# An expert loop whose matmul engine runs gate and up of the next expert before the down product of this one

## What was changed

TensorE's order becomes `gate_up(e+1)`, `hid_T(e)`, transposes of the rows of e+2, `down(e)`. ScalarE and VectorE follow: ScalarE takes the SiLU of e+1, copies the transposed rows of e+2, then copies out the product of e. The first and last experts are written out. The loops that issue weight loads (SyncE), gathers and scatters (GpSimd) are as before.

```diff
@@ -777,32 +777,55 @@
                                      wt[:, w0 + 8192 + j * D + u * 512:w0 + 8192 + j * D + (u + 1) * 512], start=(j == 0), stop=(j == 3))
                     ins.then_inc(s, 1)
 
-                def expert(i, q, last):
+                def enter(i, q):
+
                     e = 2 * i + q
                     pe.wait_ge(s_gtc.h, s_gtc.at(l, e + 1))
                     pe.wait_ge(s_wgu[q].h, s_wgu[q].at(l, 32 * i + 32))
                     gate_up(q, q * SLOT, s_gu.h)
-                    if not last:
-
-                        pe.wait_ge(s_xg[1 - q].h, s_xg[1 - q].at(l, 16 * i + 16 * (q + 1) if q == 1 else 16 * i + 16))
-                        gather_T(1 - q, xg[:, 1 - q], s_gt.h)
+
+                def turn(i, q):
+
+                    e = 2 * i + q
                     pe.wait_ge(s_hid.h, s_hid.at(l, e + 1))
                     hid_T(s_ht.h)
+
+                def fetch(i, q):
+
+                    pe.wait_ge(s_xg[q].h, s_xg[q].at(l, 16 * i + 16))
+                    gather_T(q, xg[:, q], s_gt.h)
+
+                def leave(i, q):
+
+                    e = 2 * i + q
                     pe.wait_ge(s_htc.h, s_htc.at(l, e + 1))
                     pe.wait_ge(s_wdn[q].h, s_wdn[q].at(l, 16 * i + 16))
                     if type(i) is not int or i > 0:
                         pe.wait_ge(s_y.h, s_y.at(l, e - 1))
                     down(q, q * SLOT, s_dn.h)
 
-                pe.wait_ge(s_xg[0].h, s_xg[0].at(l, 16))
-                gather_T(0, xg[:, 0], s_gt.h)
-                expert(0, 0, False)
-                expert(0, 1, False)
-                with pe.Fori(1, E // 2 - 1) as i:
-                    expert(i, 0, False)
-                    expert(i, 1, False)
-                expert(E // 2 - 1, 0, False)
-                expert(E // 2 - 1, 1, True)
+                fetch(0, 0)
+                enter(0, 0)
+                fetch(0, 1)
+
+                def round_(i):
+
+                    enter(i - 1, 1)
+                    turn(i - 1, 0)
+                    fetch(i, 0)
+                    leave(i - 1, 0)
+                    enter(i, 0)
+                    turn(i - 1, 1)
+                    fetch(i, 1)
+                    leave(i - 1, 1)
+                round_(1)
+                with pe.Fori(2, E // 2) as i:
+                    round_(i)
+                enter(E // 2 - 1, 1)
+                turn(E // 2 - 1, 0)
+                leave(E // 2 - 1, 0)
+                turn(E // 2 - 1, 1)
+                leave(E // 2 - 1, 1)
 
                 pe.wait_ge(s_y.h, s_y.at(l, E))
                 pe.wait_ge(s_ovi.h, s_ovi.at(l, 1))
@@ -1044,31 +1067,47 @@
                 def silu(q, s):
                     A(sil[64:128, :], ps[0:64, q, :], ACT.Silu).then_inc(s, 1)
 
-                def expert(i, q, last):
+                def rows_in(i, q):
+
                     e = 2 * i + q
-                    if not last:
-                        act.wait_ge(s_gt.h, s_gt.at(l, e + 2))
-                        if type(i) is not int or i > 0 or q:
-                            act.wait_ge(s_gu.h, s_gu.at(l, e))
-                        evac_hs(1 - q, s_gtc.h)
+                    act.wait_ge(s_gt.h, s_gt.at(l, e + 1))
+                    evac_hs(q, s_gtc.h)
+
+                def gated(i, q, first=False):
+
+                    e = 2 * i + q
                     act.wait_ge(s_gu.h, s_gu.at(l, e + 1))
-                    if type(i) is not int or i > 0 or q:
+                    if not first:
                         act.wait_ge(s_hid.h, s_hid.at(l, e))
                     silu(q, s_sil.h)
+
+                def rows_out(i, q):
+
+                    e = 2 * i + q
                     act.wait_ge(s_dn.h, s_dn.at(l, e + 1))
                     if type(i) is not int or i > 0:
                         act.wait_ge(s_scat[q].h, s_scat[q].at(l, 16 * i))
                     evac_y(q, s_y.h)
 
-                act.wait_ge(s_gt.h, s_gt.at(l, 1))
-                evac_hs(0, s_gtc.h)
-                expert(0, 0, False)
-                expert(0, 1, False)
-                with act.Fori(1, E // 2 - 1) as i:
-                    expert(i, 0, False)
-                    expert(i, 1, False)
-                expert(E // 2 - 1, 0, False)
-                expert(E // 2 - 1, 1, True)
+                rows_in(0, 0)
+                gated(0, 0, True)
+                rows_in(0, 1)
+                gated(0, 1)
+                rows_in(1, 0)
+                rows_out(0, 0)
+                gated(1, 0)
+                rows_in(1, 1)
+                rows_out(0, 1)
+                with act.Fori(2, E // 2) as i:
+                    gated(i - 1, 1)
+                    rows_in(i, 0)
+                    rows_out(i - 1, 0)
+                    gated(i, 0)
+                    rows_in(i, 1)
+                    rows_out(i - 1, 1)
+                gated(E // 2 - 1, 1)
+                rows_out(E // 2 - 1, 0)
+                rows_out(E // 2 - 1, 1)
                 act.wait_ge(s_scat[0].h, s_scat[0].at(l, 16 * E // 2))
                 n_ov = act.value_load(ovi[0:1, 0:1], min_val=0, max_val=NOV[l])
                 with act.Fori(0, NOV[l]) as j:
@@ -1515,22 +1554,31 @@
                 def evac_hT(s):
                     V.tensor_copy(hidT[:], ps[:, 3, 0:256].rearrange("p (j n) -> p j n", j=4)).then_inc(s, 1)
 
-                def expert(i, q):
+                def products(i, q, first=False):
+
                     e = 2 * i + q
                     v.wait_ge(s_sil.h, s_sil.at(l, e + 1))
-                    if type(i) is not int or i > 0 or q:
+                    if not first:
                         v.wait_ge(s_ht.h, s_ht.at(l, e))
                     hidden(q, s_hid.h)
+
+                def turned(i, q, first=False):
+
+                    e = 2 * i + q
                     v.wait_ge(s_ht.h, s_ht.at(l, e + 1))
-                    if type(i) is not int or i > 0 or q:
+                    if not first:
                         v.wait_ge(s_dn.h, s_dn.at(l, e))
                     evac_hT(s_htc.h)
 
-                expert(0, 0)
-                expert(0, 1)
+                products(0, 0, True)
+                turned(0, 0, True)
+                products(0, 1)
+                turned(0, 1)
                 with v.Fori(1, E // 2) as i:
-                    expert(i, 0)
-                    expert(i, 1)
+                    products(i, 0)
+                    turned(i, 0)
+                    products(i, 1)
+                    turned(i, 1)
                 v.wait_ge(s_dn.h, s_dn.at(l, E))
                 v.wait_ge(s_ovi.h, s_ovi.at(l, 1))
                 n_ov = v.value_load(ovi[0:1, 0:1], min_val=0, max_val=NOV[l])
```

## The computation

```python
D_MODEL, SEQ, CTX_LEN, DEPTH = 1024, 256, 256, 2
N_EXPERTS, TOP_K, EXPERT_HIDDEN = 32, 2, 512
...
def run(args):                       # one block of rows, its expert e
    xb, e = args
    hid = jax.nn.silu(xb @ w_gate[e]) * (xb @ w_up[e])
    return hid @ w_down[e]
...
contrib = ys[dest].astype(jnp.float32) * gate_w.reshape(-1)[order][:, None]
return jax.ops.segment_sum(contrib, token_sorted, num_segments=T).astype(h.dtype)
```

## Baseline

| | |
|---|---|
| median of three | 1873.07 us |
| profiled execution, its time / its span | 1876.88 / 1875.0 us |
| TensorE matmul busy | 1480.4 us (79%) |
| VectorE / ScalarE / GpSimd busy | 402.9 / 318.5 / 340.6 us |
| mean granted TensorE clock | 0.879 of full |
| moved by DMA | 521.07 MB, mean 278 GB/s |
| share of the chain that ended last, matmuls of gate and up / of down | 24% / 17% |

### Profiler output for the unedited kernel

How to read it: one execution, slowest core, us unless ns; L and a number is a source line. 1 busy time by engine, 2 the same in 40 slices (tenths; PEclk the granted TensorE clock), 3 DMA queues, 4 the chain that set the end, 5 groups by cost and what they waited for, 6 DMA issues and landing times.

```text
span 1875.0 us, 17520 instructions
## 1 busy us (share of the span) xinstructions
PE 1480.4 (79%) x6292; PEld 641.8 (34%) x6292; DVE 402.9 (21%) x948; ACT 318.5 (17%) x579; POOL 340.6 (18%) x422
## 2 busy tenths in 40 slices
PE   3899976989588888888887379888488887888783
PEld 1344444544322222222222144554322222222221
DVE  1001257633500000000000221772300001000101
ACT  2101233421010111111111121441111111111101
POOL 0223334200011111111111134320111111111111
PEclk9999976889688889888898689789699999989987
DMA  9965530024479999999998440204499999999991
GB/s 322 359 227 201 209 133 1 1 85 175 153 282 397 420 407 413 411 417 416 417 419 335 160 142 0 90 24 183 162 388 413 413 402 415 416 403 410 416 401 77
DMA packets 117659, 521.07 MB, mean 278 GB/s; under 512 B 18188, under 2 KB 28584, under 8 KB 67696
## 3 DMA queue, kind: packets, MB, share of 16 engines
q1 hardware_dynamic: 98576, 500.19, 67.0%
q0 software_dynamic: 11296, 15.84, 2.3%
q10 hardware_dynamic: 7744, 4.46, 0.8%
HBM read 520.62 MB, written 21.30 MB: 289 GB/s over the span
## 4 chain that ended last, share of the span: by engine, by line
PE 72%; DVE 12%; issue 5%; DMA 5%; ACT 4%; SPq 2%; POOL 1%; ACTq 0%; POOLq 0%; DVEq 0%
PE ps L764 24%; PE ps L776 17%; PE ps L536 5%; PE ps L727 5%; PE ps L533 4%; DMA wt<-in_ada_w 3%; PE ps L757 2%; ACT ar L1045 2%; PE ps L485 2%; PE ps L591 2%; PE ps L770 2%; PE ps L576 2%; DVE ar L1516 2%; DVE ar L1513 2%; SPq L380 1%
## 5 line engine op out<-in xcount | busy, mean ns | idle before, releaser
L764 PE MATMUL ps<-wt,ar 128*64 128x512 f32 x2080 | 463.9, 599 | 2.1 <-ACT ar L1039 2.1
L776 PE MATMUL ps<-wt,ar 128*64 128x512 f32 x1040 | 314.6, 761 | 36.9 <-DVE ar L1516 36.9
L764 PEld LDWEIGHTS ps<-wt,ar 128*64 128x64 f32 x2080 | 153.0, 139 | 301.8 <-issue 299.6
L1512 DVE TENSOR_TENSOR ar<-ar,ps 64x256 f32<-64x256 f32 x65 | 27.5, 423 | 910.5 <-ACT ar L1045 910.5
L776 PEld LDWEIGHTS ps<-wt,ar 128*64 128x64 f32 x1040 | 88.6, 170 | 219.4 <-issue 202.3
L770 PE MATMUL ps<-cf,ar 128*128 128x128 f32 x130 | 34.9, 354 | 145.9 <-DVE ar L1513 145.9
L1663 POOL COPY idsc<-ids 128x1 uint32 (+1 forms) x64 | 11.8, 185 | 755.1 <-ACT ar L1042 755.1
L536 PE MATMUL ps<-ar,wt 128*128 128x512 f32 (+1 forms) x320 | 119.7, 531 | 2.4 <-DVE ar L1144 2.4
L1039 ACT ACTIVATE ar<-ps 128x512 f32<-128x512 f32 x65 | 38.8, 597 | 480.0 <-PE ps L757 480.0
L1042 ACT ACTIVATE ar<-ps 128x512 f32<-128x512 f32 x65 | 38.8, 597 | 454.6 <-PE ps L776 454.6
L533 PE MATMUL ps<-wt,ar 128*128 128x512 f32 x224 | 98.3, 595 | 0.0
(11 more groups left out here) (258 smaller groups left out, 1265.2 us busy)
## 6 DMA issues: line engine op xcount, KB each, us to landing
wt<-in_expert_w_gate SPq DMA_DIRECT2D x65, 2048.0 KB, 9.8
wt<-in_expert_w_up SPq DMA_DIRECT2D x65, 2048.0 KB, 14.3
wt<-in_expert_w_down SPq DMA_DIRECT2D x65, 2048.0 KB, 11.9
wt<-in_ada_w SPq DMA_DIRECT2D x36, 1024.0 KB, 6.8
wt<-in_ada_w SPq DMA_DIRECT2D x6, 2048.0 KB, 22.9
wt<-in_w_in SPq DMA_DIRECT2D x10, 1024.0 KB, 14.8
wt<-in_w_in SPq DMA_DIRECT2D x4, 2048.0 KB, 15.7
wt<-in_w_out SPq DMA_DIRECT2D x2, 4096.0 KB, 12.8
```

Source lines behind the costliest of these rows:

```text
L764: ins = mm(ps[64 * u:64 * u + 64, q, :], hs[:, q, k % 4, 64 * (k // 4):64 * (k // 4) + 64], wt[:, w0 + u * 4096 + k * 512:w0 + u * 4096 + ...
L776: ins = mm(ps[64 * u:64 * u + 64, 4 + q, :], hidT[:, 2 * (j % 2) + j // 2, :], wt[:, w0 + 8192 + j * D + u * 512:w0 + 8192 + j * D + (u + ...
```

## Expected

Transfers and matmul engine were taken as nearly level; late gathers would make 16.6 us an expert, 0.75 more, times 62 is 47 us, less 5 at the tails: 1915 us, 8 times in 10 between 1862 and 1975.

## Measured

The edit cost 3.4% of the run time.

The changed kernel took 1940.47 us (median of 4 executions, 1929.67 to 1950.85) against 1875.64 us for the kernel before (1872.89 to 1879.37): a ratio of 1.0344, 95% interval 1.0283 to 1.0405. The profiled execution spans 1927.8 us against 1875.0 us.

The account below looks back on a forecast made before the run.

Parts of the forecast that it names:

- rows that are gathered too late: Expert loop: the matmul engine waits some 3 us for gathered rows; 0.75 us more an expert, times 62 is 47 us.
- the gain of the tails: After the last weights: a shorter tail gives perhaps 5 us, taken off the loss.
- filling TensorE's gap: Expert loop: next gate and up cover the 3.49 us idle before the down product; at most 1% gained, some 10 us.
- the gather behind the scatter: GpSimd: rows land 10.9 us after the down product; with transposes and down product a cycle of 15.3 to 17.8 us.
- only the gather is added: Expert loop: the late gather is the cost added; no byte is cut and the transfers' period is 15.75 us.
- the clock falls in the down product: Down product: half clock in a little over half of the experts, 6.17 us instead of 3.65; estimate 16.6 us an expert.
- the forecast's slow case: Expert loop where the clock falls in the down product: 10.9 + 0.75 + 6.17 = 17.8 us a cycle.

## Review

### Why the prediction was right, and where it was not

**The direction held, and the size in part by luck.** The forecast was 1915 us, 8 times in 10 between 1862 and 1975, slower with 0.65. It was built on one cause, rows that are gathered too late, and with the gain of the tails taken off it came to 42 us of loss. The kernel took 1940.47 us against 1875.64, 65 us more. With the gate and up loads issued first, which leaves the late rows alone, the kernel took 1896.27 us, 24 us more than the 1871.93 of the kernel before beside it. So the cause that was forecast was priced too high, and a second one, which the forecast left out, brought the total near to it and past it.

**The main cause.** The new order of TensorE moves every down product behind the next gate and up, but the two engines that issue transfers kept their old program order, in which something had to wait for a down product first. On SyncE the gate and up loads stand behind a down load: a slot free at 884.15 us was refilled from 889.81 us on (layer 0). On GpSimd the gather stands behind a scatter: rows needed at 1667.6 came at 1670.1 us (layer 1). With the gate and up loads issued first the kernel took 1896.27 us, with the gather issued first 1887.14, with both 1852.91, where the changed kernel took 1940.47 and the old one 1871.93 beside these runs. Mending both takes away all of the loss and 19 us more; mending one leaves 24 or 15 us of it.

**That filling TensorE's gap can shorten the loop by 1% at most, some 10 us, since the transfers are level with TensorE: the limit held.** (From 418 to the 425 GB/s that the forecast took for the best slices is 1.7%.) With both orders mended the transfers run at 416 to 419 GB/s and a block in the middle of the loop takes what it took before (15.98 and 15.73 us against 15.88 and 15.70). Leaving 1 MB of the 6.3 MB of each expert unloaded brought this kernel to 1708.2 us, one execution, and left the old order at 1875.43, also one. What the new order wins inside TensorE cannot come out as time in the middle of the loop while the bytes are the same.

**That shorter tails give 5 us: right as a sum, made of two larger parts.** In the changed kernel the last block took 4.6 us where it took 13.1, in each layer, since no gate and up stands in front of its down product any more. Against these 17 us, the first blocks of the two layers came 12 us later in all. With both orders mended the loops' ends give more, 17.5 us in each layer from the first block to the 32nd, less 11 us by which the first blocks come later: the span fell from 1875.0 to 1851.1 us. In layer 0 of that kernel the second and third block also took 12.9 and 11.7 us where they took 16.1 and 17.3 before.

**That the gather behind the scatter sets a cycle of 10.9 + 0.75 us plus the down product, 15.3 to 17.8 us: the mechanism is right, its mean too high.** In layer 1 it was 11.0 us from the end of a down product to the transposes, and 17.0 us for the cycle. With the late rows as the only cause a block took 16.39 and 16.25 us in the middle of the two layers, where the forecast had 16.6. In the changed kernel it took 16.52 and 17.19; that the first is near 16.6 is luck.

**That only the gather is added, and the transfers go on at their old rate: this step failed.** The forecast took the period of the transfers as 15.75 us, set by their bytes at 418 GB/s, and gave the issue of the weight loads no term. That issue now hangs on the down product, and the rate fell from 414 to 397 GB/s in layer 0 and from 411 to 374 in layer 1. Issuing the gate and up loads first took 44 us off the changed kernel, 4.3 us of it inside the loop of layer 0 and 25.8 inside that of layer 1. Mending the gather's order alone left the kernel 0.9% slower than before. TensorE's waits do not show this share by themselves: in 300 us of layer 0 it waited 56.1 us on weights in the changed kernel, and 57.5 with both orders mended, when it was the bytes that it waited for.

**That the clock falls in the down product of a little over half of the experts, to 6.17 us from 3.65: wrong as a mixture and in the price.** Where TensorE waits in front of gate and up, these take the half clock (681 ns a matmul in the middle of layer 0, down at 598); where it waits in front of transposes and down product, the down product does (802 ns in layer 1, gate and up at 595). In layer 1 nearly every down product was slow, 4.8 to 5.9 us each, so that most cycles came to 17.0 us and not to the 17.8 of the forecast's slow case; in the middle of layer 0 none was.

### What to carry to other kernels

- When an engine's order is turned, go through every in-order program that issues its data: which wait of the old order stands in front of a transfer whose buffer is now free earlier? Loads and gathers want to stand in the order in which their buffers come free, and not by expert.
- Take such an order apart one issuer at a time and then together. Here each mended alone gave 44 and 53 us, both gave 88, and only with both was the kernel faster than before. The name on the longest wait misled: in the middle of layer 0 TensorE waited mostly on weights, and mending the gather took a block from 16.52 to 15.97 us where mending the weights' order took it to 16.39.
- A DMA share near 1.0 does not say that the bytes set the time: it was 1.00 at 402 GB/s where late rows set the pace (layer 0 with the gate and up loads first), and 1.01 in the old order, where leaving out 1 MB of the 6.3 MB of each expert gained nothing. Cutting bytes in both orders tells which of them is bound by bytes: the new order with both issues mended took some 145 us less (executions on two chips, 8 us apart for the kernel before).

### What the runs showed of the hardware

The half clock followed the place of the wait and not the kind of work: gate and up in layer 0, the down product in layer 1. After 2.91 us of idle in front of gate and up the granted clock fell within the group, and 32 matmuls took 8.78 us in place of 7.09. One microsecond each, the column before the DMA share is the clock (after the change):

```profile
891.00:892.00 1.00, 0.34 (x2) 0.20 (x4) 0.00 (x0) 0.00 (x0) 0.85 (x2) 1.00 0.93 385
892.00:893.00 1.00, 1.00 (x6) 0.39 (x4) 0.00 (x0) 0.00 (x0) 0.30 (x1) 0.69 1.09 459
893.00:894.00 1.00, 1.00 (x4) 0.24 (x2) 0.00 (x0) 0.00 (x0) 0.74 (x1) 0.50 1.06 418
```

With a wait in front of gate and up and none in front of transposes, in the middle of the loops of the kernel with both orders mended, no down product ran slow (598 ns mean, and the same over all 1040 matmuls of the down products). With 1 MB of the 6.3 MB of an expert left out of that kernel, its 22 waits on weights between 600 and 900 us sum to 34.4 us (1.6 each) where the 19 of the full kernel sum to 57.5 (3.0 each). The clock was 1.00 over that stretch, against 0.93, and a matmul of gate and up took 595 ns in place of 665. So the shorter waits went with a clock that did not fall at all.

One core drew 416 to 419 GB/s over stretches of 300 us, mostly in 2 MB loads. The Trainium skill, "DMA: Bandwidth & Descriptors" (section "Where 436 GB/s comes from"), puts the ceiling of the fabric at 435 GB/s; the 419 GB/s of the fullest 300 us here stay 4% under it.
